# Regrouping split fp32 matmul passes in the feed-forward input and gate/branch stages: two units over four PSUM banks, and one unit over two

## The chip, the cores and the metric

The kernel runs on one NeuronCore of a Trainium2 chip, in one launch. The metric is the device time of one execution in microseconds. A change of this kernel's time by under 0.2% (4.1 us) can hardly be told from none.

## What is computed

A sequence of 256 tokens of width 1024 goes through one first block (a recurrent and an attention mixer and a mixture of 32 experts) and then through two layers of a second block. The stages that matter here are those of the second block, cut from the reference:

```python
def swiglu(x, w_in, w_out):
    a, b = jnp.split(x @ w_in, 2, axis=-1)
    return (jax.nn.silu(a) * b) @ w_out
...
for l in range(DEPTH_2):
    x = x + 0.5 * rmsnorm_2(swiglu(rmsnorm_2(x, ffn1_pre_g[l]), w_ffn1_in[l], w_ffn1_out[l]), ffn1_post_g[l])
    h = rmsnorm_2(x, mix_pre_g[l])
    ...
    branch = jnp.einsum('blmc,mcd->blmd', ys, w_branch[l])
    gates = jax.nn.sigmoid((gate + b_gate[l]).reshape(bsz, L, N_BRANCH, D_MODEL))
    y = jnp.sum(gates * branch, axis=2) @ w_out[l]
    x = x + rmsnorm_2(y, mix_post_g[l])
    x = x + 0.5 * rmsnorm_2(swiglu(rmsnorm_2(x, ffn2_pre_g[l]), w_ffn2_in[l], w_ffn2_out[l]), ffn2_post_g[l])
```

The inner width of the feed-forward part is 2816, that is 22 tiles of 128. All data is fp32.

## The kernel before, in words

**Split products.** A weight unit is 1024 KB: 128 partitions by 2048 words. TensorE multiplies fp32 words in the rounded form fp32r; to keep accuracy, each operand is split into a rounded high part and a low part (the rest), and three products are summed: high by high, high by low, low by high. ScalarE writes the high part of a unit (`unit_hi`, L1610) into one of four buffers `whi_r`; VectorE writes the low part in place into the unit's slot of the ring (`unit_lo`, L1617) and raises `unit_lo`; TensorE waits for that count in `unit_parts` (L1621). In the text, "lo of in.15" is this VectorE instruction for unit in.15.

**Two lengths of pass.** Where the moving operand holds the high and the low columns of all 256 tokens side by side, one pass of 512 columns does high by high and high by low at once (a long pass), and one of 256 columns does low by high (a short pass). One job is one PSUM bank with 8 long and 8 short passes (K is 8 tiles of 128): one long, eight short, seven long. A unit of the input matrix has two jobs, `a` and `b` (the gate column and the up column of one tile).

**The feed-forward stage** (`ffn_tensor`, L1740) runs four times: `f1` and `f2` in each of two layers. Units in.0 and in.1 are multiplied unsplit (`whole_half`, L1694); in.2 to in.21 are split and go through `wide_columns` (L1648, passes on L1655, L1657, L1659); 11 output units follow (L1764). Behind each input unit, ScalarE and VectorE read its two banks: ScalarE copies the upper half of a bank (L1810) and applies SiLU (L1813), VectorE adds the lower half (L1891), multiplies, and splits the result. In their programs, the split of unit i+1 of the split units (in.i+3 in iteration i) stands ahead of the reading of in.i (L1797 to L1813, L1877 to L1896), so both engines do them in that order.

**What sets the order.** Eight banks are dealt out to jobs in a fixed round (`LAYER_JOBS`); `f1` leaves out one bank ahead of each of the units in.4, in.6, ... in.16 (`SKIPPED`). `B.claim` makes TensorE wait until the job that had the bank before was read. Weights come through a ring of six slots by one queue of SyncE in order (`load_units`, L543): each load waits until the unit that held the slot before is given back, which for an input unit is when its job `b` is filled (`given_back`). The slots follow the units round, with one exception, unit 15 of a layer, which is in.15 of `f1`:

```python
TWICE = 15
LAYER_SLOTS = [i % SLOTS if i < TWICE else 0 if i == TWICE else (i - 1) % SLOTS for i in range(len(LAYER_UNITS))]
```

So in.15 of `f1` is loaded into slot 0 behind in.12, three units earlier, and in.19 behind in.15, four earlier; every other unit of `f1` takes the slot of a unit at least six earlier.

**The gate and branch units** at the end of the mixer: 13 of them a layer (`WIDE`) go through `wide_end` (L1663), with the same one, eight and seven passes for each of two banks (L1674, L1676, L1678).

Of the kernel before, what the change touches and what calls it, by code (L numbers as in the profile page):

```python
# [8 lines left out]
P = 128  # L9
T = 256  # L10
TT = T // P
D = 1024
KT = D // P
# [22 lines left out]
FT = FF // P  # L36
# [26 lines left out]
WHOLE_UNITS = 2  # L63
# [356 lines left out]
def split(ap, n):  # L420

    return ap.rearrange("p (n b) -> p n b", n=n)
# [1172 lines left out]
def passes_of(stationary, moving):  # L1595

    return ((stationary[0], moving[0]), (stationary[0], moving[1]), (stationary[1], moving[0]))


def sofar(f, n):  # L1600

    return n if f == "f2" else 0
# [18 lines left out]
def unit_parts(pe, m, U, F, f, names, j, his, k):  # L1621

    pe.wait_ge(*F.at("unit_lo", SPLIT_BEFORE[f] + j + 1))
    return [v.rearrange("p (k n) -> p k n", k=k) for v in (his[j % len(his)], m.ring_r[U.slot(names[j])])]
# [20 lines left out]
    return mm  # L1645


def wide_columns(pe, B, ps, jobs, parts, both):  # L1648


    for c, job in enumerate(jobs):
        B.claim(pe, job)
        bank = ps[B.bank(job)]
        hi, lo = [w[:, :, c * P:(c + 1) * P] for w in parts]
        pe.matmul(bank[:], hi[:, 0, :], both[:, 0, :], start=True, stop=False)  # L1655
        for k in range(KT):
            pe.matmul(bank[:, 0:T], lo[:, k, :], both[:, k, 0:T], start=False, stop=False)  # L1657
        for k in range(1, KT):
            mm = pe.matmul(bank[:], hi[:, k, :], both[:, k, :], start=False, stop=k == KT - 1)  # L1659
        mm.then_inc(B.full(job), 1)  # L1660


def wide_end(pe, B, ps, jobs, parts, both, first):  # L1663


    for c, job in enumerate(jobs):
        B.claim(pe, job)
        bank = ps[B.bank(job)][:]
        hi, lo = [w[:, :, c * P:(c + 1) * P] for w in parts]
        if len(both[0].shape) == 4:  # L1670
            halves = bank.rearrange("p (h t n) -> p h t n", h=2, t=TT)
        else:
            halves = split(bank, 2)
        pe.matmul(halves, hi[:, 0, :], both[0], start=True, stop=False)  # L1674
        for k in range(KT):
            pe.matmul(halves[:, first], lo[:, k, :], both[k][:, first], start=False, stop=False)  # L1676
        for k in range(1, KT):
            mm = pe.matmul(halves, hi[:, k, :], both[k], start=False, stop=k == KT - 1)  # L1678
        mm.then_inc(B.full(job), 1)


def whole_half(pe, B, U, ps, m, job, unit, t, ready=None, between=None):


    pe.wait_ge(*U.landed(unit))
    w = m.ring[U.slot(unit)].rearrange("p (k n) -> p k n", k=KT)
    for c in range(2):
        if between and c == 1:
            between()
        out = ps[B.bank(job)][:, c * T + t * P:c * T + (t + 1) * P]  # L1690
        for k in range(KT):
            if ready and c == 0 and k % 2 == 0:
                pe.wait_ge(*ready[k // 2])
            mm = pe.matmul(out, w[:, k, c * P:(c + 1) * P], m.hfull[:, k, t * P:(t + 1) * P], start=k == 0,  # L1694
                           stop=k == KT - 1)
    if t == TT - 1:
        mm.then_inc(B.full(job), 1)


def ffn_unit_names(f):  # L1700
    return [n for n, _ in ffn_units(f)]


def ffn_split_names(f):
    return ffn_unit_names(f)[WHOLE_UNITS:]
# [11 lines left out]
def turn_half(pe, B, ps, m, F, f, t):  # L1717

    pe.wait_ge(*rows_ready(F, f, t))
    for i in range(4):  # L1720
        job = f"{f}.n.{i}"
        if t == 0:
            B.claim(pe, job)
        for k in range(2):
            mm = pe.transpose(ps[B.bank(job)][:, k * T + t * P:k * T + t * P + P],
                              m.xn[:, t, (2 * i + k) * P:(2 * i + k + 1) * P], m.c["ident"])
        mm.then_inc(F["turned"] if t == 0 else B.full(job), 1)
# [12 lines left out]
def ffn_tensor(pe, m, ps, B, U, F, f):  # L1740

    units = ffn_unit_names(f)
    split_units = ffn_split_names(f)
    jobs = [f"{f}.in.{i}" for i in range(WHOLE_UNITS)]

    turn_half(pe, B, ps, m, F, f, 0)
    B.claim(pe, jobs[0])
    whole_half(pe, B, U, ps, m, jobs[0], units[0], 0,
               [F.at(("whole", "whole_act")[i % 2], FFN_BEFORE[f] + i // 2 + 1) for i in range(4)])
    B.claim(pe, jobs[1])  # L1750
    whole_half(pe, B, U, ps, m, jobs[1], units[1], 0, None, lambda: turn_half(pe, B, ps, m, F, f, 1))
    whole_half(pe, B, U, ps, m, jobs[0], units[0], 1, [B.drained(f"{f}.n.{i}") for i in range(4)])
    whole_half(pe, B, U, ps, m, jobs[1], units[1], 1)
    pe.wait_ge(*F.at("x_lo", FFN_BEFORE[f] + TT))
    for i in range(WHOLE_UNITS, FT):
        parts = unit_parts(pe, m, U, F, f, split_units, i - WHOLE_UNITS, m.whi_r, KT)
        wide_columns(pe, B, ps, [f"{f}.in.{i}.{n}" for n in "ab"], parts, m.both_r)

    def out_matmuls(parts, kk, n, t):
        job = f"{f}.out.{n}.{t}"  # L1760
        turns = passes_of([x[:, kk, t * P:(t + 1) * P] for x in (m.hid_r, m.hidlo_r)],
                          [w[:, kk % 2, n * 512:(n + 1) * 512] for w in parts])
        for q, (x, w) in enumerate(turns):
            mm = pe.matmul(ps[B.bank(job)][:], x, w, start=kk + q == 0, stop=kk == FT - 1 and q == 2)  # L1764
        return mm

    for n in range(2):
        for t in range(TT):
            B.claim(pe, f"{f}.out.{n}.{t}")
    held_from = FT // 2 - HELD_UNITS  # L1770
    for i in range(held_from):
        parts = unit_parts(pe, m, U, F, f, split_units, FT + i - WHOLE_UNITS, m.whi_r, 2)
        for kk in (2 * i, 2 * i + 1):
            pe.wait_ge(*F.at("ffn_hid", sofar(f, FT) + kk + 1))
            for n in range(2):
                for t in range(TT):
                    mm = out_matmuls(parts, kk, n, t)
        mm.then_inc(U.parts_sem, 1)

    held = [unit_parts(pe, m, U, F, f, split_units, FT + i - WHOLE_UNITS, m.whi_r, 2) for i in range(held_from, FT // 2)]  # L1780
    pe.wait_ge(*F.at("ffn_hid", sofar(f, FT) + FT))
    for t in range(TT):
        for n in range(2):
            for i in range(held_from, FT // 2):
                for kk in (2 * i, 2 * i + 1):
                    mm = out_matmuls(held[i - held_from], kk, n, t)
                if (t, n) == (1, 1) and i < FT // 2 - 1:
                    mm.then_inc(U.parts_sem, 1)
            mm.then_inc(B.full(f"{f}.out.{n}.{t}"), 1)
# [203 lines left out]
def mix_tensor(pe, m, ps, B, U, F):  # L1993
# [265 lines left out]
    def end_columns(name, b, i, held):  # L2259

        job = f"{name}.{b}.{i}"
        if is_wide(name, b, i):
            parts = unit_parts(pe, m, U, F, "end", END_SPLIT, END_SPLIT.index(job), m.ehi_r, KT)
            if name == "g":
                wide_end(pe, B, ps, end_jobs(name, b, i), parts, m.mboth_r, 0)
            else:
                wide_end(pe, B, ps, end_jobs(name, b, i), parts, m.yboth_r[b - 1], 1)
            return
        B.claim(pe, job)
        parts = unit_parts(pe, m, U, F, "end", END_SPLIT, END_SPLIT.index(job), m.ehi_r, KT)  # L2270
        split_columns(pe, B, ps, job, parts, held)
# [886 lines left out]
def build(nc, x, const, first, second, layer, post, post2, normf, w_first, w_experts, w_layers, out):  # L3158
    with ExitStack() as ctx:
# [216 lines left out]
        @block.tensor  # L3376
        def _(pe):
            pe.sem_inc(parts, LAYER_PARTS)
            first_tensor(pe, m, ps, B1, U1, F)
            moe_tensor(pe, m, ps, F, M, experts_landed)  # L3380
            keep_clock(pe, m, ps[GATE], 8)
            for l in range(LAYERS):
                B, U, G = layer_parts(l)
                pe.wait_ge(layer_loads, l * 16 + 16)
                ffn_tensor(pe, m, ps, B, U, G, "f1")
                mix_tensor(pe, m, ps, B, U, G)
                ffn_tensor(pe, m, ps, B, U, G, "f2")
                close(G)
# [166 lines left out]
```

## Time and profile before

| | |
|---|---|
| median of 3 runs | 2065.85 us (2065.59 to 2068.99) |
| span of the profiled execution | 2065.9 us |
| its own time beside the span | the page gives the span alone; it is 0.05 us from the median |
| TensorE matmuls busy | 1909.0 us, 92%, 11974 instructions |
| weight loads busy (beside the matmuls) | 1529.2 us, 74% |
| VectorE busy | 1163.1 us, 56% |
| ScalarE busy | 897.5 us, 43% |
| mean granted TensorE clock | 0.968 of full speed |

The first 590 us are the first block and its experts; the second block takes the rest, and there TensorE is busy throughout. In the rows further down, PE is TensorE's matmuls, DVE VectorE, ACT ScalarE, SPq SyncE's issue of transfers; a number in square brackets is idle time of the engine just before the instruction and, behind the arrow, what ended it.

### The profile page before, as it was taken

Reading aid. Unit: us, or ns where it says so; the run is one execution under the profiler, and the core shown is the slowest. Engines: PE = TensorE matmul, PEld = TensorE weight load, DVE = VectorE, ACT = ScalarE, POOL = GpSimd, SP = SyncE. Lnnn points to the kernel's source line nnn. Section 1 sums busy time; section 2 is a strip of 40 time slices with the busy share of each in tenths; the row PEclk is TensorE's granted clock in tenths of the full one; section 3 lists DMA queues with packets and bytes.
Section 4 is the critical chain, followed back from the end, with each engine's and each line's share of the span. In section 5 each row is a group of like instructions: output and inputs, shape, how many; then the busy total and the mean of one; then the engine's idle time right before and its main releaser. Section 6 shows DMA issues by size and latency. Waiting matters only on the chain.

```text
span 2065.9 us, 29171 instructions
## 1 busy us (share of the span) xinstructions
PE 1909.0 (92%) x11974; PEld 1529.2 (74%) x11974; DVE 1163.1 (56%) x1632; ACT 897.5 (43%) x1338; POOL 43.8 (2%) x99
## 2 busy tenths in 40 slices
PE   8998666766689999999999999999999999999998
PEld 8983222212168888999988988888888999889887
DVE  5761111100056756568876776476674779766763
ACT  5531000000044544568653654454444677645542
POOL 0010000000010000000000000000000000000000
PEclk9999888888799999999999999999999999999999
DMA  8489999999983655534444555445555434455552
GB/s 329 181 329 388 425 428 426 426 427 426 427 352 128 256 187 184 185 122 144 153 171 176 206 187 199 163 165 215 193 183 183 164 123 154 147 180 207 185 194 90
DMA packets 58001, 486.00 MB, mean 235 GB/s; under 512 B 6464, under 2 KB 6464, under 8 KB 7712
## 3 DMA queue, kind: packets, MB, share of 16 engines
q1 hardware_dynamic: 56736, 476.24, 60.6%
q0 software_dynamic: 1152, 8.16, 1.0%
q8 instruction: 82, 1.34, 0.3%
q14 instruction: 31, 0.25, 0.0%
HBM read 483.33 MB, written 1.05 MB: 234 GB/s over the span
## 4 chain that ended last, share of the span: by engine, by line
PE 77%; DMA 18%; ACT 1%; DVE 1%; issue 1%; SPq 0%; POOL 0%; DVEq 0%; ACTq 0%; POOLq 0%
DMA ring<-in_w_experts 16%; PE bank L1644 16%; PE bank L1659 12%; PE bank L1764 11%; PE bank L2022 8%; PE bank L1657 7%; PE bank L1678 4%; PE bank L1694 3%; PE bank L1676 2%; DMA work<-in_w_experts 2%; PE bank L1655 2%; PE bank L1479 1%; PE bank L1127 1%; ACT work L2508 1%; PE bank L1674 1%; PE bank L2229 1%
## 5 line engine op out<-in xcount | busy, mean ns | idle before, releaser
L1617 DVE TENSOR_TENSOR ring_parts<-ring,work_parts 128x2048 fp32r<-128x2048 f32 x168 | 384.5, 2291 | 184.5 <-ACT work_parts L1610 155.1
L1610 ACT ACTIVATE work_parts<-ring 128x2048 fp32r<-128x2048 f32 x118 | 224.9, 1911 | 105.5 <-PE bank L1764 76.7
L1659 PE MATMUL bank<-work_parts 128*128 128x512 f32 x840 | 213.2, 393 | 0.0
L1644 PE MATMUL bank<-pair_parts,ring_parts 128*128 128x256 f32 x672 | 189.9, 283 | 0.0
L1657 PEld LDWEIGHTS bank<-work_parts,ring_parts 128*128 128x128 f32 x1280 | 174.6, 190 | 12.3
L1657 PE MATMUL bank<-work_parts,ring_parts 128*128 128x256 f32 x1280 | 178.5, 282 | 0.0
L1659 PEld LDWEIGHTS bank<-work_parts 128*128 128x128 f32 x840 | 150.1, 189 | 26.2
L1764 PE MATMUL bank<-work_parts 128*128 128x512 f32 x512 | 161.5, 389 | 0.0
L1617 DVE TENSOR_TENSOR ring_parts<-ring,columns_parts 128x2048 fp32r<-128x2048 f32 x56 | 128.3, 2290 | 53.0 <-ACT columns_parts L1610 25.1
L1405 DVE TENSOR_TENSOR work<-work,bank 128x512 f32<-128x512 f32 x8 | 5.5, 688 | 251.8 <-PE bank L1479 251.8
L1479 PE MATMUL bank<-work 128*32 128x512 f32 x512 | 85.5, 804 | 61.6 <-DMA work<-in_w_experts 61.6
L1644 PE MATMUL bank<-pair_parts,work_parts 128*128 128x256 f32 x768 | 139.6, 284 | 0.0
L1764 PE MATMUL bank<-ring_parts,work_parts 128*128 128x512 f32 x352 | 136.9, 389 | 0.0
L1644 PEld LDWEIGHTS bank<-pair_parts,ring_parts 128*128 128x128 f32 x672 | 128.3, 191 | 0.0
L1479 PE MATMUL bank<-ring,work 128*32 128x512 f32 x512 | 77.4, 715 | 47.7 <-DMA ring<-in_w_experts 47.5
L1644 PEld LDWEIGHTS bank<-pair_parts,work_parts 128*128 128x128 f32 x768 | 119.5, 191 | 1.5 <-issue 1.3
L1764 PEld LDWEIGHTS bank<-work_parts 128*128 128x128 f32 x512 | 96.1, 188 | 20.0
L1479 PEld LDWEIGHTS bank<-work 128*32 128x32 f32 x512 | 16.5, 129 | 126.8 <-DMA work<-in_w_experts 95.0
L1813 ACT ACTIVATE work<-work 128x256 f32<-128x256 f32 x80 | 33.4, 418 | 147.8 <-DVE work L1891 147.8
L1479 PEld LDWEIGHTS bank<-ring,work 128*32 128x32 f32 x512 | 14.7, 121 | 105.8 <-DMA ring<-in_w_experts 57.5
L1644 PE MATMUL bank<-pair_parts,columns_parts 128*128 128x256 f32 x448 | 82.0, 285 | 0.0
L1891 DVE TENSOR_TENSOR rows<-rows,bank 128x256 f32<-128x256 f32 x80 | 33.7, 422 | 83.8 <-ACT rows L1810 83.8
(451 smaller groups left out, 3713.3 us busy)
## 6 DMA issues: line engine op xcount, KB each, us to landing
ring<-in_w_layers SPq DMA_DIRECT2D x242, 1024.0 KB, 4.9
work<-in_w_experts SPq DMA_DIRECT2D x42, 2048.0 KB, 36.2
ring<-in_w_experts SPq DMA_DIRECT2D x36, 1024.0 KB, 23.2
ring<-in_w_experts SPq DMA_DIRECT2D x14, 2048.0 KB, 37.4
work<-in_w_experts SPq DMA_DIRECT2D x20, 1024.0 KB, 10.1
ring<-in_w_first SPq DMA_DIRECT2D x16, 1024.0 KB, 7.9
tail<-in_w_experts SPq DMA_DIRECT2D x7, 2048.0 KB, 40.5
columns<-in_w_experts SPq DMA_DIRECT2D x8, 1024.0 KB, 42.0
```

The source lines that it names most:

```text
L1479: mm = pe.matmul(ps[bank][rows_of(e), :], m.hc[:, k, rows_of(e)], w[:, e, :], start=k == 0, stop=k == KT - 1)
L1610: act.activation(his[j % len(his)], m.ring[U.slot(names[j])], ACT.Copy).then_inc(F["unit_hi"], 1)
L1617: dve.tensor_tensor(m.ring_r[slot], m.ring[slot], his[j % len(his)].bitcast(F32), ALU.subtract).then_inc(F["unit_lo"], 1)
L1644: mm = pe.matmul(out, w, x, start=k + n == 0, stop=k == KT - 1 and n == 2)
L1655: pe.matmul(bank[:], hi[:, 0, :], both[:, 0, :], start=True, stop=False)
L1657: pe.matmul(bank[:, 0:T], lo[:, k, :], both[:, k, 0:T], start=False, stop=False)
L1659: mm = pe.matmul(bank[:], hi[:, k, :], both[:, k, :], start=False, stop=k == KT - 1)
L1676: pe.matmul(halves[:, first], lo[:, k, :], both[k][:, first], start=False, stop=False)
L1678: mm = pe.matmul(halves, hi[:, k, :], both[k], start=False, stop=k == KT - 1)
L1694: mm = pe.matmul(out, w[:, k, c * P:(c + 1) * P], m.hfull[:, k, t * P:(t + 1) * P], start=k == 0, stop=k == KT - 1)
L1764: mm = pe.matmul(ps[B.bank(job)][:], x, w, start=kk + q == 0, stop=kk == FT - 1 and q == 2)
L2022: mm = pe.matmul(ps[B.bank(job)][:], x, w, start=kk + n == 0, stop=kk == KT - 1 and n == 2)
```

## The change

`wide_columns` becomes `wide_pair`: it takes two input units at a time. First all the parts of both units are waited for and four banks are claimed; then come four long passes (the first of each bank), the 32 short passes of all four banks, and seven long passes for each bank in turn. `wide_end` does the same with the two banks of one unit: two long passes, 16 short ones, 14 long ones. The number of passes, their operands and the programs of the other engines stay as they are.

```diff
-def wide_columns(pe, B, ps, jobs, parts, both):
+def wide_pair(pe, B, ps, jobs, parts, both):
+    for job in jobs:
+        B.claim(pe, job)
+    banks = [ps[B.bank(job)] for job in jobs]
+    hi, lo = [[parts[i // 2][n][:, :, i % 2 * P:(i % 2 + 1) * P] for i in range(len(jobs))] for n in range(2)]
+    for i in range(len(jobs)):
+        pe.matmul(banks[i][:], hi[i][:, 0, :], both[:, 0, :], start=True, stop=False)
+    for i in range(len(jobs)):
+        for k in range(KT):
+            pe.matmul(banks[i][:, 0:T], lo[i][:, k, :], both[:, k, 0:T], start=False, stop=False)
+    for i, job in enumerate(jobs):
+        for k in range(1, KT):
+            mm = pe.matmul(banks[i][:], hi[i][:, k, :], both[:, k, :], start=False, stop=k == KT - 1)
+        mm.then_inc(B.full(job), 1)
...
 def wide_end(pe, B, ps, jobs, parts, both, first):
...
+    for job in jobs:
+        B.claim(pe, job)
...
+    for c in range(2):
+        pe.matmul(halves[c], hi[c][:, 0, :], both[0], start=True, stop=False)
+    for c in range(2):
+        for k in range(KT):
+            pe.matmul(halves[c][:, first], lo[c][:, k, :], both[k][:, first], start=False, stop=False)
     for c, job in enumerate(jobs):
         for k in range(1, KT):
-            mm = pe.matmul(halves, hi[:, k, :], both[k], start=False, stop=k == KT - 1)
+            mm = pe.matmul(halves[c], hi[c][:, k, :], both[k], start=False, stop=k == KT - 1)
         mm.then_inc(B.full(job), 1)
...
-    for i in range(WHOLE_UNITS, FT):
-        parts = unit_parts(pe, m, U, F, f, split_units, i - WHOLE_UNITS, m.whi_r, KT)
-        wide_columns(pe, B, ps, [f"{f}.in.{i}.{n}" for n in "ab"], parts, m.both_r)
+    for i in range(WHOLE_UNITS, FT, 2):
+        parts = [unit_parts(pe, m, U, F, f, split_units, j - WHOLE_UNITS, m.whi_r, KT) for j in (i, i + 1)]
+        wide_pair(pe, B, ps, [f"{f}.in.{j}.{n}" for j in (i, i + 1) for n in "ab"], parts, m.both_r)
```

On TensorE, units in.14 and in.15 of `f1` stand before as four jobs, each with its own wait (the lo of in.14 in the first row, that of in.15 in the seventh; `work_parts` and `ring_parts` hold the high and low parts, `bank4` to `bank7` are the jobs' banks):

```order
L1655 MATMUL bank4<-work_parts 128x512 [waits bank4_read,b_unit_lo]
L1657 MATMUL bank4<-work_parts,ring_parts 128x256 x8
L1659 MATMUL bank4<-work_parts 128x512 x7
L1655 MATMUL bank5<-work_parts 128x512 [waits bank5_read]
L1657 MATMUL bank5<-work_parts,ring_parts 128x256 x8
L1659 MATMUL bank5<-work_parts 128x512 x7
L1655 MATMUL bank6<-work_parts 128x512 [waits bank6_read,b_unit_lo]
L1657 MATMUL bank6<-work_parts,ring_parts 128x256 x8
L1659 MATMUL bank6<-work_parts 128x512 x7
L1655 MATMUL bank7<-work_parts 128x512 [waits bank7_read]
```

In the changed kernel the same two units are one group, whose first row holds all the waits, the lo of in.15 and bank 7 (which in.12.a had before) among them:

```order
L1656 MATMUL bank4<-work_parts 128x512 [waits bank5_read,bank6_read,bank4_read,bank7_read,b_unit_lo]
L1656 MATMUL bank5<-work_parts 128x512
L1656 MATMUL bank6<-work_parts 128x512
L1656 MATMUL bank7<-work_parts 128x512
L1659 MATMUL bank4<-work_parts,ring_parts 128x256 x8
L1659 MATMUL bank5<-work_parts,ring_parts 128x256 x8
L1659 MATMUL bank6<-work_parts,ring_parts 128x256 x8
L1659 MATMUL bank7<-work_parts,ring_parts 128x256 x8
L1662 MATMUL bank4<-work_parts 128x512 x7
```

The wait for in.15 moved from half way through the two units to their start, and bank 5, which filled second of four after 16 long and 16 short passes, now fills after 18 long and 32 short ones. The group of in.12 and in.13 ahead of it has the banks 7, 0, 1 and 2 in the same order:

```order
L1656 MATMUL bank7<-work_parts,columns_parts 128x512 [waits bank0_read,bank1_read,bank7_read,bank2_read,b_unit_lo]
L1656 MATMUL bank0<-work_parts,columns_parts 128x512
L1656 MATMUL bank1<-work_parts 128x512
L1656 MATMUL bank2<-work_parts 128x512
L1659 MATMUL bank7<-work_parts,ring_parts 128x256 x8
L1659 MATMUL bank0<-work_parts,ring_parts 128x256 x8
```

Here bank 0 is in.12.b, whose filling gives in.12's slot back; it moved behind the short passes of in.13.

## Rows read from the trace of the kernel before

**Rows 1.** The page, chain that ended last, shares of the span by engine

```profile
PE 77%; DMA 18%; ACT 1%; DVE 1%; issue 1%; SPq 0%; POOL 0%; DVEq 0%; ACTq 0%; POOLq 0%
```

**Rows 2.** Stretches, first-layer f1 inputs: us, busy (instructions) by engine, clock, DMA

```profile
610.00:720.00 110.00, 110.00 (x631) 96.74 (x630) 77.95 (x111) 52.50 (x73) 0.00 (x0) 1.00 0.51 190
```

**Rows 3.** The chain in order of time: start us, us to the next piece, what

```profile
711.09 0.23 PE bank L1655
711.32 0.95 PE bank L1657 x8
712.27 1.61 PE bank L1659 x7
...
719.47 54.41 PE bank L1764 x240
```

**Rows 4.** The same chain over the whole span, a run of short passes

```profile
1109.95 5.75 PE bank L1644 x48
```

**Rows 5.** Timeline of PE, first long passes behind 48 short ones: start us, us, what

```profile
1115.54 0.40 PE L2022 MATMUL bank<-work_parts 128*128 128x512 f32 x1
...
1117.16 0.39 PE L2022 MATMUL bank<-ring_parts,work_parts 128*128 128x512 f32 x1
```

**Rows 6.** Timeline of PE, first passes of in.14 and in.15, f1, first layer

```profile
674.62 0.39 PE L1655 MATMUL bank<-work_parts 128*128 128x512 f32 x1
...
680.20 0.39 PE L1655 MATMUL bank<-work_parts 128*128 128x512 f32 x1
```

**Rows 7.** Timeline of DVE, ACT and SyncE's queue, splitting in.14, in.15 and in.16

```profile
660.27 2.29 DVE L1617 TENSOR_TENSOR ring_parts<-ring,work_parts 128x2048 fp32r<-128x2048 f32 x1
...
669.22 22.67 SPq L543 DMA_DIRECT2D ring<-in_w_layers  x8
674.07 1.92 ACT L1610 ACTIVATE work_parts<-ring 128x2048 fp32r<-128x2048 f32 x1 [10.04 <-DMA ring<-in_w_layers]
...
676.02 2.29 DVE L1617 TENSOR_TENSOR ring_parts<-ring,work_parts 128x2048 fp32r<-128x2048 f32 x1 [10.29 <-ACT work_parts L1610]
678.23 0.41 DVE L1891 TENSOR_TENSOR work<-work,bank 128x256 f32<-128x256 f32 x1
...
681.20 2.29 DVE L1617 TENSOR_TENSOR ring_parts<-ring,columns_parts 128x2048 fp32r<-128x2048 f32 x1
```

**Rows 8.** The same in the second layer: load of in.15, VectorE's read of in.12.a

```profile
1404.00 1.92 SPq L543 DMA_DIRECT2D ring<-in_w_layers  x4
...
1413.12 0.41 DVE L1891 TENSOR_TENSOR work<-work,bank 128x256 f32<-128x256 f32 x1
```

**Rows 9.** Timeline, f2 of the first layer: lo of in.21 and its first pass

```profile
1245.44 2.29 DVE L1617 TENSOR_TENSOR ring_parts<-ring,work_parts 128x2048 fp32r<-128x2048 f32 x1
...
1259.78 0.39 PE L1655 MATMUL bank<-work_parts 128*128 128x512 f32 x1
```

**Rows 10.** Timeline, start of f1: lo of in.3 and the first pass of in.2

```profile
603.27 2.29 DVE L1617 TENSOR_TENSOR ring_parts<-ring,work_parts 128x2048 fp32r<-128x2048 f32 x1 [0.39 <-ACT work_parts L1610]
...
607.49 0.48 PE L1655 MATMUL bank<-work_parts 128*128 128x512 f32 x1
```

**Rows 11.** Timeline, second unit of wide_end: its lo and its first pass

```profile
1037.77 2.28 DVE L1617 TENSOR_TENSOR ring_parts<-ring,work_parts 128x2048 fp32r<-128x2048 f32 x1
...
1042.75 0.39 PE L1674 MATMUL bank<-pair_parts,work_parts 128*128 128x512 f32 x1
```

**Rows 12.** Timeline of PE in the experts, passes ahead of and behind an idle time

```profile
556.65 1.07 PE L1479 MATMUL bank<-ring,work 128*32 128x512 f32 x8 [0.47 <-DMA ring<-in_w_experts]
561.53 3.64 PE L1479 MATMUL bank<-work 128*32 128x512 f32 x16 [3.82 <-DMA work<-in_w_experts]
```

**Rows 13.** Stretches around idle times, columns as in rows 2

```profile
360.20:368.20 8.00, 6.84 (x32) 1.21 (x32) 0.00 (x0) 0.00 (x0) 0.00 (x0) 0.50 1.00 426
...
588.50:591.20 2.70, 0.00 (x1) 0.00 (x0) 1.51 (x2) 1.84 (x4) 2.34 (x6) 1.00 1.03 428
591.30:598.00 6.70, 6.68 (x59) 6.47 (x60) 4.50 (x5) 2.94 (x5) 2.88 (x7) 1.00 0.95 383
...
556.70:557.70 1.00, 1.00 (x8) 0.10 (x8) 0.00 (x0) 0.00 (x0) 0.00 (x0) 1.00 0.88 377
561.60:565.10 3.50, 3.50 (x16) 0.53 (x16) 0.00 (x0) 0.00 (x0) 0.00 (x0) 0.50 1.00 426
```

More of the change, by code:

```diff
@@ L1645, in column_half @@
     return mm
-def wide_columns(pe, B, ps, jobs, parts, both):
-    for c, job in enumerate(jobs):
+def wide_pair(pe, B, ps, jobs, parts, both):
+    for job in jobs:
         B.claim(pe, job)
-        bank = ps[B.bank(job)]
-        hi, lo = [w[:, :, c * P:(c + 1) * P] for w in parts]
-        pe.matmul(bank[:], hi[:, 0, :], both[:, 0, :], start=True, stop=False)
+    banks = [ps[B.bank(job)] for job in jobs]
[3 more added lines that the diff above has]
+    for i in range(len(jobs)):
@@ L1656, in wide_columns @@
         for k in range(KT):
-            pe.matmul(bank[:, 0:T], lo[:, k, :], both[:, k, 0:T], start=False, stop=False)
+            pe.matmul(banks[i][:, 0:T], lo[i][:, k, :], both[:, k, 0:T], start=False, stop=False)
+    for i, job in enumerate(jobs):
         for k in range(1, KT):
-            mm = pe.matmul(bank[:], hi[:, k, :], both[:, k, :], start=False, stop=k == KT - 1)
+            mm = pe.matmul(banks[i][:], hi[i][:, k, :], both[:, k, :], start=False, stop=k == KT - 1)
         mm.then_inc(B.full(job), 1)
@@ L1663, in wide_end @@
 def wide_end(pe, B, ps, jobs, parts, both, first):
-    for c, job in enumerate(jobs):
[L1667 to L1676, printed above, removed]
+    for job in jobs:
+        B.claim(pe, job)
@@ new lines, in wide_end @@
+    banks = [ps[B.bank(job)][:] for job in jobs]
+    if len(both[0].shape) == 4:
+        halves = [bank.rearrange("p (h t n) -> p h t n", h=2, t=TT) for bank in banks]
+    else:
+        halves = [split(bank, 2) for bank in banks]
+    hi, lo = [[w[:, :, c * P:(c + 1) * P] for c in range(2)] for w in parts]
+    for c in range(2):
[3 more added lines that the diff above has]
+            pe.matmul(halves[c][:, first], lo[c][:, k, :], both[k][:, first], start=False, stop=False)
```

## The prediction

> **What bounds the kernel now.** I read the chain that ended last first: 77% of the span is TensorE [rows 1], and behind the experts it is nearly all. The table by stretches then shows the stage that the change touches: in 110 us of `f1`'s input units TensorE is busy for all 110.00, at clock 1.00, while VectorE has 77.95 and ScalarE 52.50 [rows 2]. So a microsecond taken from TensorE's order there is gained, and one added as a wait is lost; the other engines matter only where they come too late.
>
> **What the regrouping saves.** In the chain one job stands as three pieces, 0.23 us for its first long pass, 0.95 for the eight short ones and 1.61 for the other seven long ones: 2.79 us [rows 3]. Undisturbed, long passes follow each other every 54.41 / 240 = 0.2267 us [rows 3] and short ones every 5.75 / 48 = 0.1198 [rows 4]. Eight of each would be 1.814 + 0.958 = 2.772. So each change from short to long and back costs 0.02 us: the seven long passes take 1.61 where 7 x 0.2267 is 1.587, and the short ones win a little back. Is that price one of the change, or of the number of short passes? Behind 48 short passes the first seven long ones take 1117.16 - 1115.54 = 1.62 us [rows 5], no more than behind eight. So it is one price a change, and I take 0.020.
>
> The change leaves one where four stood in a pair, in 10 pairs of each of 4 stages: 40 x 3 x 0.020 = 2.4 us. In `wide_end` one is left where two stood, 26 units: 0.5 us. Together **-2.9 us**, bounds 0 and -2.9. The number of passes and weight loads stays, so nothing else of TensorE's own work changes.
>
> The Trainium skill, "TensorE: Matmul & The Clock Gate", section "Back-to-back issue gap", gives N / 2.4 + 2.5 ns for a warm pass, whatever stands ahead of it; by it (an estimate, 216 and 109 ns) regrouping would be worth nothing, and my sum would come out 2.9 us higher. The rows, 227 and 120 ns with 20 ns a change, do not agree with it, and they decide.
>
> **What the regrouping delays.** A pair takes 4 x 2.794 - 3 x 0.020 = 11.11 us. Two things move in it. The lo of its second unit is now wanted at the start, 5.59 us sooner. And its first unit's job `b` fills later: 4 x 0.227 + 32 x 0.120 + 14 x 0.227 + 0.02 = 7.94 us from the start where it was 5.59. On that filling wait the load into the unit's ring slot and the next high part in its buffer. For each place I ask whether the lo still comes in time.
>
> - *Regular units.* The lo of in.14 was done at 660.27 + 2.29 = 662.56 and wanted at 674.62 [rows 6, 7]: 12.06 us early. In `f2` that of in.21 was done at 1247.73 and wanted at 1259.78 [rows 9], 12.05. Less 5.59 and 2.35, some 4.1 us are left: no wait.
> - *First pair of a stage.* The lo of in.3 ends at 605.56, the first pass of in.2 starts at 607.49 [rows 10]: 1.93 us to spare, and nothing ahead of it moves. No wait.
> - *wide_end.* A unit's second bank fills when it did, its first one after 9 long and 16 short passes, 3.96 us instead of 2.79. The least time to spare I found is 1042.75 - 1040.05 = 2.70 us for the second unit [rows 11]. No wait.
> - *in.15 of f1.* Here it breaks. Its load takes the slot of in.12, and goes out at 669.22, when in.12.b has just filled. ScalarE, idle for 10.04 us, splits off the high part at 674.07, VectorE, idle for 10.29, the low part at 676.02, and behind that reads in.12.a from 678.23 to 678.64 [rows 7]. From filling to that end it is 9.42 us. Before, in.15 was wanted at 680.20 [rows 6], 1.9 us after its lo. Now in.15 is in one pair with in.14. Its pair starts, at the earliest, when VectorE has read in.12.a too: in the changed order the first row waits for bank 7, and that was in.12.a's.
>
> From the start of the pair of in.12 and in.13: in.12.b is filled after 7.94 + 0.16 (a long pass is 389 ns long where the next follows after 227, rows 6); the chain of 9.42 ends at 17.52; with 0.05 for the semaphore it is 17.57. TensorE wants to go on at 11.11. **It waits 6.5 us**, and everything behind it with it. In the second layer the load goes out at 1404.00 and the read of in.12.a ends at 1413.53 [rows 8], 9.53 us: the same wait. Two waits: +13.0 us. The bounds: 6.1 each if bank 7 were no matter (the lo alone), 6.8 if issue and landing slip a little.
>
> What comes late next? VectorE turned a unit round in 681.20 - 676.02 = 5.18 us when it had to catch up [rows 7], 10.36 for a pair of 11.11. So it catches up by 0.75 us a pair, and the pairs of in.16, in.18 and in.20 find their lo ready, with about 1 us to spare. in.19 is loaded behind in.15, which fills at the end of its pair; 9.2 us of load and splits fit into the 11.11 of the pair between.
>
> **The clock behind the wait.** A dense stage has no idle of this length. In the experts, TensorE stood still for 3.82 us and was then at 0.50, half clock (1.2 GHz), for the 3.5 us that follow; 16 passes took 3.64 us, where 8 at 1.00 took 1.07 [rows 12, 13]: 1.82 against 1.07. Elsewhere 8.0 us behind an idle were at half clock. After the 2.75 us at 588.5 the clock stayed at 1.00 [rows 13]. The wait here is longer than all of these, so I take the row with 3.5 us: 3.5 x (1 - 1.07 / 1.82) = 1.4, **+2.8 us** for two waits. Bounds: 0, and 8.0 x 0.41 = 3.3 each. The same page of the Trainium skill, section "HAM oscillation", warns of idle gaps between bursts of matmuls, behind which a burst starts throttled; the trace agrees (0.50 behind 3.82 us). By it the change is worse than its wait alone.
>
> **The sum:** -2.9 + 13.0 + 2.8 = +12.9 us. The profiled execution has a span of 2065.9, and the median of the runs is 2065.85, so nothing is to be put between them: **2078.8 us**, 0.6% slower.
>
> **The rivals.**
> - *The wait without the clock.* If the clock stays up, or is back as TensorE starts, it is 2065.9 - 2.9 + 13.0 = 2076.0. For it speaks the 2.75 us idle without a loss; against it the 3.82 us with one.
> - *No wait: the gain stands.* If the load of in.15 did not hang on in.12.b, or its splits were done 6.5 us earlier, only the regrouping would be left: 2063.0, not slower, though within 0.2%. It decides at 11.11 us between the filling of in.12.b (at 8.1) and the end of VectorE's read: under 3.0 us for load and two splits. Against it, the three alone took 4.85, 1.92 and 2.29 us [rows 7].
> - *The waits come back.* The four banks of a pair now fill 6.3, 7.9, 9.5 and 11.1 us behind its start, where one filled every 2.79. If ScalarE and VectorE, which pass each unit to and fro, needed over 11.11 us for a pair, every pair would wait; at 11.6 it were 0.5 x 36 = 18 us more, 2097. Against it stand the 10.36 us. In a milder form the pairs of in.16 to in.20, with 1 us to spare, wait 1 us each: +3 a layer, 2085.
>
> **How the numbers follow.** Forecast 0.70, wait without clock loss 0.14, no wait 0.05, waits that come back 0.08, the rest 0.03. The predicted time is that of the forecast. The range goes from the shorter waits without clock loss and the full gain (2 x 6.1 - 2.9 = +9.3, so 2075) to one wait with 8.0 us at half clock, one with 3.5 and no gain from regrouping (13.0 + 3.3 + 1.4 = +17.7, so 2084). It leaves out the no-wait case and most of the returning waits. Under 0.2% (4.1 us) a change is hardly told from none here. Faster by more than that needs over 4.1 us where regrouping has at most 2.9: 0.02. Within it lies the no-wait case: 0.05. Slower: 0.93.
>
> **What would show it.** In the changed profile, `f1` of each layer has one gap of 6 to 7 us on TensorE, ahead of the first pass of in.14 (L1656), about 67 us behind the start of in.2, ended by VectorE (the split on L1617, or the read of a bank); behind it some us at clock 0.50. The load of in.15 goes out about 2.1 us later. The nine other pairs start every 11.11 us instead of 11.17, and `f2`, without a gap, is some 0.6 us shorter. No such gap, or several of them, would make the prediction wrong; so would a pair of 11.17 us for the first term.

## The result and the profile after

The changed kernel takes 2080.54 us (median of 5 runs, 2079.88 to 2081.52), the kernel before 2067.28 beside it (5 runs): ratio 1.0065, 95% interval 1.0055 to 1.0076. It is slower by 13.3 us. The span of its profiled execution is 2078.8 us, 1.74 us less than that execution's own time.

The table of waits of TensorE, second block (microseconds in all, times, longest), shows what is new:

```profile
PE bank L1656 <- DVE work L1897: 13.0, 2, 6.6
PE bank L1731 <- DVE rows L1938: 1.2, 2, 0.6
```

L1656 is the row of first passes of a pair, L1897 VectorE's addition that reads a bank. Two waits, one a layer; the kernel before has none there. The second row was there before as well, with other line numbers.

The chain in order of time, `f1` of the first layer, shows where (start, time to the next piece, what):

```profile
650.95 0.91 PE bank L1656 x4
651.86 3.83 PE bank L1659 x32
655.69 6.37 PE bank L1662 x28
662.07 0.91 PE bank L1656 x4
662.97 3.83 PE bank L1659 x32
666.81 3.21 PE bank L1662 x14
670.02 0.02 issue
670.04 4.78 DMA ring<-in_w_layers
...
674.89 1.92 ACT work_parts L1610
676.81 0.02 issue
676.84 2.29 DVE ring_parts L1617
679.13 0.34 DVE work L1897
679.47 0.14 issue
679.61 2.04 PE bank L1656 x4
681.65 5.09 PE bank L1659 x32
686.75 6.37 PE bank L1662 x28
693.12 0.91 PE bank L1656 x4
```

A pair is 0.91 + 3.83 + 6.37 = 11.11 us, where four jobs of 2.79 [rows 3] are 11.16. Then the chain leaves TensorE in the middle of the pair of in.12 and in.13, behind the first 14 long passes, which fill in.12's banks, and goes over the load of in.15, its two splits and the read of in.12.a, the instructions of [rows 7]. TensorE ends its pair meanwhile and stands:

```profile
679.61 2.04 PE L1656 MATMUL bank<-work_parts 128*128 128x512 f32 x4 [6.43 <-DVE work L1897]
...
692.96 0.61 PE L1656 MATMUL bank<-work_parts,columns_parts 128*128 128x512 f32 x2
```

That is the timeline of PE; the next pair starts 692.96 - 679.61 = 13.35 us later, not 11.11. Its first four long passes take 2.04 us of the chain instead of 0.91, and the 32 short ones 5.09 instead of 3.83. The table by stretches says why (the stretch, its us, busy us (instructions) of PE, of PEld, the weight loads, and of DVE, ACT and POOL, then the clock, the busy share of the DMA engines and GB/s):

```profile
606.24:673.10 66.86, 66.86 (x387) 58.95 (x385) 44.78 (x64) 29.24 (x41) 0.00 (x0) 1.00 0.41 142
679.70:684.40 4.70, 4.70 (x18) 4.31 (x19) 3.95 (x6) 2.56 (x4) 0.00 (x0) 0.50 0.37 157
684.50:692.90 8.40, 8.40 (x47) 7.33 (x47) 6.41 (x12) 5.65 (x8) 0.00 (x0) 1.00 0.01 2
1422.00:1425.10 3.10, 3.10 (x11) 2.71 (x12) 2.36 (x5) 2.54 (x4) 0.00 (x0) 0.50 0.54 230
1425.20:1434.50 9.30, 9.30 (x55) 8.23 (x54) 7.45 (x12) 5.23 (x7) 0.00 (x0) 1.00 0.01 2
```

Behind the wait TensorE runs at half clock (1.2 GHz, 0.50) for 4.8 us in the first layer and 3.2 in the second, and at 1.00 behind that; up to the wait it had 1.00 too. The two idle times are nearly alike (6.43 and 6.55 us); why the half clock is shorter in the second layer is left open.

**Where the 12.9 us of the two spans lie**, from the starts of the passes (first pass of in.2 to the first of the output units, and the 13 units of `wide_end`), in us:

| | before | after | difference |
|---|---|---|---|
| experts and before, up to in.2 of the first f1 | 607.49 | 606.24 | -1.25 |
| f1, first layer | 111.82 | 120.06 | +8.24 |
| f1, second layer | 111.82 | 119.48 | +7.66 |
| f2, both layers | 223.64 | 222.46 | -1.18 |
| wide_end, both layers | 145.48 | 144.98 | -0.50 |

The first row is no effect of the change: the start of in.2 lay between 606.2 and 611.6 us in the profiles of this study, whatever the kernel. By its own stages the change costs +14.2 us. What the table leaves out is 0.1 us shorter. In the kernel before, the first layer's `f1` is read from 607.49 [rows 10] to this row of the timeline of PE:

```profile
719.31 0.39 PE L1764 MATMUL bank<-work_parts 128*128 128x512 f32 x1
```

and in the changed kernel between these two:

```profile
606.24 0.71 PE L1656 MATMUL bank<-work_parts 128*128 128x512 f32 x2
...
726.30 0.39 PE L1770 MATMUL bank<-work_parts 128*128 128x512 f32 x1
```

### The profile page after: what moved, and what is told of

It is laid out like the page before. It is cut to its first block, busy times and chain, and to the rows that moved or that the text cites. A ratio compares the mean times of both kernels' runs of the same rounds, so it can differ in the third digit from the quotient of the medians.

```text
span 2078.8 us, 29215 instructions
## 1 busy us (share of the span) xinstructions
PE 1908.1 (92%) x11974; PEld 1531.0 (74%) x11974; DVE 1165.9 (56%) x1632; ACT 892.1 (43%) x1338; POOL 43.7 (2%) x99
## 3 DMA queue, kind: packets, MB, share of 16 engines
HBM read 483.33 MB, written 1.05 MB: 233 GB/s over the span
## 4 chain that ended last, share of the span: by engine, by line
PE 76%; DMA 19%; DVE 2%; ACT 2%; issue 1%; SPq 0%; POOL 0%; DVEq 0%; ACTq 0%; POOLq 0%
DMA ring<-in_w_experts 16%; PE bank L1644 16%; PE bank L1662 12%; PE bank L1770 11%; PE bank L2028 8%; PE bank L1659 7%; PE bank L1684 4%; PE bank L1700 3%; PE bank L1681 2%; DMA work<-in_w_experts 2%; PE bank L1656 2%; PE bank L1479 1%; PE bank L1127 1%; ACT work L2514 1%; PE bank L1678 1%
## 5 line engine op out<-in xcount | busy, mean ns | idle before, releaser
L1617 DVE TENSOR_TENSOR ring_parts<-ring,work_parts 128x2048 fp32r<-128x2048 f32 x168 | 384.7, 2291 | 192.8 <-ACT work_parts L1610 163.7
L1662 PE MATMUL bank<-work_parts 128*128 128x512 f32 x840 | 197.5, 390 | 0.0
L1662 PEld LDWEIGHTS bank<-work_parts 128*128 128x128 f32 x840 | 156.4, 188 | 31.7
L1659 PEld LDWEIGHTS bank<-work_parts,ring_parts 128*128 128x128 f32 x1280 | 161.0, 194 | 3.4
L1659 PE MATMUL bank<-work_parts,ring_parts 128*128 128x256 f32 x1280 | 161.7, 285 | 0.0
L1770 PE MATMUL bank<-work_parts 128*128 128x512 f32 x512 | 161.6, 389 | 0.0
L1617 DVE TENSOR_TENSOR ring_parts<-ring,columns_parts 128x2048 fp32r<-128x2048 f32 x56 | 128.2, 2290 | 53.1 <-ACT columns_parts L1610 25.2
L1770 PEld LDWEIGHTS bank<-work_parts 128*128 128x128 f32 x512 | 96.1, 188 | 19.9
L2028 PE MATMUL bank<-work_parts,pair_parts 128*128 128x512 f32 x256 | 80.8, 390 | 0.0
```

The source lines that it names most:

```text
L1617: dve.tensor_tensor(m.ring_r[slot], m.ring[slot], his[j % len(his)].bitcast(F32), ALU.subtract).then_inc(F["unit_lo"], 1)
L1659: pe.matmul(banks[i][:, 0:T], lo[i][:, k, :], both[:, k, 0:T], start=False, stop=False)
L1662: mm = pe.matmul(banks[i][:], hi[i][:, k, :], both[:, k, :], start=False, stop=k == KT - 1)
L2028: mm = pe.matmul(ps[B.bank(job)][:], x, w, start=kk + n == 0, stop=kk == KT - 1 and n == 2)
```

## The experiments

The stage times in this section are read as in the table above; "f1" without a layer is the first one.

### The slot of in.15: e1_slot and e6_slot_before

Both kernels with the ring's extra use of slot 0 moved out of the split input units:

```diff
-TWICE = 15
+TWICE = 27
```

The changed kernel with it:

> The changed kernel with one number changed: the ring's extra use of slot 0 falls to unit 27 of a layer (the output unit out.5 of f1, behind out.2) instead of unit 15 (in.15 behind in.12). Theory (the whole loss is the load of in.15 coming late): both gaps of 6.4 to 6.6 us ahead of in.14 and the half clock behind them go; all ten pairs of every stage start 11.11 us apart; about 2.9 us faster than the kernel before, 0.14%, span some 2063 us; out.5 is not late, by about 1.6 us. Rival (the pairs' bunched outputs keep ScalarE and VectorE late): gaps stay somewhere in f1 and the time stays within 3 us of the changed kernel's, some 2078.

Measured: 2064.26 us (median) against 2068.40, ratio 0.9984, interval 0.9976 to 0.9993; span 2062.9. No wait on L1656 is left in the table of waits, whose longest rows are now the old ones:

```profile
PE bank L1731 <- DVE rows L1938: 1.2, 2, 0.6
PE bank L1644 <- DVE ring_parts L1617: 0.8, 2, 0.4
```

Timeline of PE in the same kernel: start of the first `f1`, the place where the changed one stood, end of the first `f1`:

```profile
607.39 0.71 PE L1656 MATMUL bank<-work_parts 128*128 128x512 f32 x2
...
674.17 1.07 PE L1656 MATMUL bank<-work_parts 128*128 128x512 f32 x4
675.08 4.00 PE L1659 MATMUL bank<-work_parts,ring_parts 128*128 128x256 f32 x32
678.91 6.54 PE L1662 MATMUL bank<-work_parts 128*128 128x512 f32 x28
685.28 0.62 PE L1656 MATMUL bank<-work_parts,columns_parts 128*128 128x512 f32 x2
...
718.62 0.39 PE L1770 MATMUL bank<-work_parts 128*128 128x512 f32 x1
```

The pair of in.14 and in.15 starts at 674.17 and the next 11.11 us later. All four stages take 111.23 us, 0.59 less than before, and `wide_end` 72.49 a layer instead of 72.74. So the regrouping gives 4 x 0.59 + 2 x 0.25 = 2.9 us, and the whole loss of the changed kernel hangs on that one load. By the medians this version is 0.16% faster than the kernel before, which alone is hardly to be told from none; the stages of the trace show the gain.

The kernel before with the same line:

> The kernel before, with the extra use of slot 0 at unit 27 of a layer as in the run e1_slot, and nothing else. Theory (the gain of e1_slot is the regrouping's alone): no stage changes, 111.82 us from the first pass of in.2 to the first of the output units in f1, and the time is that of the kernel before within 0.1%. Rival (the late load of in.15 cost the kernel before something too): f1 gets shorter by up to 1 us a layer.

Measured: ratio 1.0002, interval 0.9993 to 1.0011; f1 111.83 and 111.82 us. The slot alone gives nothing; the late load of in.15 was hidden in the kernel before.

### Moving the wait: e8_slot16 and e9_slot17

```diff
-TWICE = 15
+TWICE = 16
```

> The changed kernel with the extra use of slot 0 at unit 16 (in.16 behind in.12, and so in.19 behind in.16, three units). Theory (a wait arises where the second unit of a pair is loaded behind the first unit of the pair ahead): no gap ahead of in.14; one gap ahead of in.18, of 6.1 to 6.6 us, with half clock behind it; f1 takes 119.5 to 120 us as in the changed kernel. Rival (the wait belongs to the pair of in.14 and in.15 for another reason): the gap stays ahead of in.14.

Measured (one run): the long wait moved to in.18, and its length nearly stayed, 6.2 and 6.3 us (timeline of PE, first layer); in front of in.16 a short one of 0.5 and 0.7 us came up, for a bank, which was not expected:

```profile
685.24 0.71 PE L1656 MATMUL bank<-work_parts,columns_parts 128*128 128x512 f32 x2 [0.54 <-DVE work L1897]
...
702.81 2.05 PE L1656 MATMUL bank<-work_parts 128*128 128x512 f32 x4 [6.20 <-DVE ring_parts L1617]
```

f1 takes 120.9 and 120.0 us, the first 0.9 over what was expected. Here the wait ends with the split itself (L1617), since `f1` leaves out no bank ahead of in.18, and the pair's banks are long free.

With 17 in the same place:

> The changed kernel with the extra use of slot 0 at unit 17 (in.17 behind in.12, and in.19 behind in.17, the last unit of the pair ahead). Theory: in.19 can be loaded only when the pair of in.16 and in.17 has ended, so load and splits lie bare: a gap of 9.2 to 9.6 us ahead of in.18 in place of 6.5, half clock behind it; f1 takes 122 to 123 us. Rival (only the order of the queue or the banks decide, not the distance to the slot's last unit): a gap of 6.5 us or less.

Measured (one run); timeline, first layer, the load, the splits and the pass that waits:

```profile
699.14 2.74 SPq L543 DMA_DIRECT2D ring<-in_w_layers  x5
704.19 1.91 ACT L1610 ACTIVATE work_parts<-ring 128x2048 fp32r<-128x2048 f32 x1 [13.76 <-DMA ring<-in_w_layers]
706.13 2.29 DVE L1617 TENSOR_TENSOR ring_parts<-ring,work_parts 128x2048 fp32r<-128x2048 f32 x1 [14.00 <-ACT work_parts L1610]
...
708.53 2.05 PE L1656 MATMUL bank<-work_parts 128*128 128x512 f32 x4 [9.42 <-DVE ring_parts L1617]
```

The load goes out as the pair of in.16 and in.17 ends, and TensorE stands 9.4 us (9.3 in the second layer); f1 takes 122.6 and 122.3. The wait follows the distance to the slot's last unit, as the theory has it.

### The clock behind the wait: e2_filled

```diff
+        if f == "f1" and i == 14:
+            pe.wait_ge(*B.drained("f1.in.10.b"))
+            ready = unit_parts(pe, m, U, F, f, split_units, i - WHOLE_UNITS, m.whi_r, KT)
+            for k in range(26):
+                pe.matmul(ps[B.bank("f1.in.10.b")][:], ready[0][:, 0, 0:P], m.both_r[:, k % KT, :], start=True, stop=True)
```

> The changed kernel with 26 long passes (5.9 us) of no use to the result, into a bank that nobody holds, while TensorE waits ahead of in.14 in f1. Theory (the stretch at half clock is a loss of its own behind the wait): the wait stays, TensorE goes on with in.14 at the same time, but at clock 1.00, and the pair of in.14 and in.15 takes 11.11 us instead of 13.35 and 12.65; 3.8 us less than the changed kernel, some 2075 to 2076. Rival (the longer pair comes from the late splits of its neighbours, not from the clock): the pair stays over 12.5 us and the time where it was.

Measured: the clock stays at 1.00 over the wait and the pair behind it, and that pair takes 11.20 us in both layers (stretches of the first, columns as above):

```profile
677.90:684.40 6.50, 5.98 (x27) 4.63 (x25) 2.62 (x2) 2.23 (x3) 0.00 (x0) 1.00 1.00 423
684.50:695.60 11.10, 11.10 (x64) 9.85 (x65) 8.53 (x13) 6.26 (x11) 0.00 (x0) 1.00 0.17 70
```

f1 takes 117.96 us where the changed kernel takes 120.06, and 118.09 where it takes 119.48: the half clock cost 2.1 + 1.4 = 3.5 us. Over the regrouped stage without a wait (111.23) the wait alone is then 6.7 and 6.9. The whole time says less: the median is 2080.75 where 2075 to 2076 was expected, ratio 1.0053, interval 1.0038 to 1.0069, which overlaps that of the changed kernel; in its profile the experts took some 5 us longer. The stages show it, the medians don't.

### Taking the pair apart: e7_apart and e10_from14

```diff
-        parts = [unit_parts(...) for j in (i, i + 1)]
-        wide_pair(...)
+        for js in ((i,), (i + 1,)) if f == "f1" and i == 14 else ((i, i + 1),):
+            parts = [unit_parts(...) for j in js]
+            wide_pair(...)
```

> The changed kernel, with in.14 and in.15 of f1 as two groups of one unit instead of one pair. Theory: in.14 starts with no wait; in.12.b still fills 2.1 us later than in the kernel before, which takes the 1.9 us that in.15 had to spare, so TensorE waits some 0.5 us ahead of in.15, no half clock; f1 takes 111.23 + 0.06 + 0.5 = 111.8 us and the whole some 2064 us. Rival (the wait is the bank of in.12.a and not the split, or the bunched outputs): the wait is 0.9 us or more, or moves to a later pair.

Measured: ratio 1.0052, interval 1.0037 to 1.0068; span 2078.8. The expected 2064 was wrong. Timeline of PE:

```profile
681.76 0.70 PE L1656 MATMUL bank<-work_parts 128*128 128x512 f32 x2 [0.91 <-DVE work L1898]
682.30 2.07 PE L1659 MATMUL bank<-work_parts,ring_parts 128*128 128x256 f32 x16
684.22 3.36 PE L1662 MATMUL bank<-work_parts 128*128 128x512 f32 x14
692.12 0.69 PE L1656 MATMUL bank<-work_parts,columns_parts 128*128 128x512 f32 x2 [4.55 <-DVE work L1898]
```

0.91 us ahead of in.15 (the bank of in.12.a, claimed at the unit's start, not only its split), then 4.55 ahead of the pair of in.16 and in.17, and a lower clock behind that (mean 0.58 from 692.2 to 696.0; the pair takes 12.70 us). f1 takes 118.7 and 118.8 us. I had overlooked that all units behind the late load have little to spare. In the kernel before, VectorE turns them round in 5.18 us where TensorE takes 5.59 [rows 7], so from 1.9 us at in.15 [rows 6, 7] the spare time grows by 0.4 a unit. A pair asks for 5.59. If in.14 and in.15 don't wait, the next pair does.

The same edit with `i >= 14`, so that no pair follows in `f1`:

> The changed kernel, with pairs in f1 only up to in.12 and in.13; from in.14 on, each unit of f1 is a group of its own. Theory (behind the late load of in.15 every unit of f1 has less to spare than the 5.59 us by which a pair wants its second unit sooner): the 0.9 us ahead of in.15 that the run e7_apart showed stay, the 4.55 us ahead of in.16 go, no half clock; f1 takes 111.23 + 0.08 + 0.95 = 112.3 us, and the whole is within 0.1% of the kernel before. Rival (the waits come from the two engines' lag after the first six pairs, whatever follows): waits of 4 us or more stay behind in.15.

Measured: ratio 0.9999, interval 0.9990 to 1.0008. The 0.92 stays, another 0.56 for a bank comes ahead of in.16, and nothing behind it; no half clock:

```profile
680.39 0.70 PE L1656 MATMUL bank<-work_parts 128*128 128x512 f32 x2 [0.92 <-DVE work L1898]
...
686.75 0.70 PE L1656 MATMUL bank<-work_parts,columns_parts 128*128 128x512 f32 x2 [0.56 <-DVE rows L1898]
```

f1 takes 113.3 us, 1.0 more than expected: the second wait, and 0.25 us by which each wait costs more than the idle that the profile shows (the last pass runs out, and the first one behind a wait takes longer). By the stages the two `f1` lose 2.9 us, more than the 1.7 that `f2` and `wide_end` gain.

### The price of a change of length: e3_alternate, e4_two_changes, e11_twos

The kernel before with other orders of the short (s) and long (L) passes in a bank, where it has L, eight s, seven L. In turn (`wide_columns` shown; `wide_end` alike):

```diff
-        for k in range(KT):
-            pe.matmul(bank[:, 0:T], lo[:, k, :], both[:, k, 0:T], start=False, stop=False)
         for k in range(1, KT):
+            for j in (k - 1, k) if k == KT - 1 else (k - 1,):
+                pe.matmul(bank[:, 0:T], lo[:, j, :], both[:, j, 0:T], start=False, stop=False)
             mm = pe.matmul(bank[:], hi[:, k, :], both[:, k, :], start=False, stop=k == KT - 1)
```

> The kernel before with long and short passes in turn in each bank of both functions (one long, then short, long, short, long and so on; two short ones stand together once, ahead of the last long one), instead of one, eight, seven. Theory of the prediction (each change from short to long and back costs 20 ns): six more changes in each of 212 banks, 0.12 us a bank, +25 us, some 2092. Rival (the price belongs to what a run of short passes leaves behind; a single short one behind a long one takes 113 ns where it takes 120 in a run, and the long one behind it is not slowed): a bank takes 8 x 0.227 + 8 x 0.113 = 2.72 us instead of 2.79, 212 banks, -15 us, some 2052.

Measured: ratio 1.0027, interval 1.0018 to 1.0036; 112.9 us a stage. Neither: +1.05 us a stage where the price of the prediction gives +4.8 and the rival -2.9. Two runs of four, and four runs of two, in `wide_columns` alone:

```diff
+        for g in range(2):
+            for k in range(4 * g, 4 * g + 4):
+                pe.matmul(bank[:, 0:T], lo[:, k, :], both[:, k, 0:T], start=False, stop=False)
+            for k in (range(1, 4), range(4, KT))[g]:
+                mm = pe.matmul(bank[:], hi[:, k, :], both[:, k, :], start=False, stop=k == KT - 1)
```

> The kernel before with two runs of four short passes in each bank of the feed-forward inputs: one long, four short, three long, four short, four long. Theory of the prediction (a fixed price a change, whatever the length of the run): a bank takes 2.81 us instead of 2.79 and a stage of 40 banks 0.8 us longer, 112.8 from the first pass of in.2 to the first of the output units. Rival (the price grows with the run of short passes): two runs of four cost together what one of eight does or less, 112.0 or under.

Measured (one run): 111.96 us a stage, +0.14 and not +0.8, within the rival's 112.0, though two runs of four cost a little more than one of eight and not the same or less. The price is not the same for every change.

```diff
+        for g in range(4):
+            for k in (2 * g, 2 * g + 1):
+                pe.matmul(bank[:, 0:T], lo[:, k, :], both[:, k, 0:T], start=False, stop=False)
+            for k in range(2 * g + 1, min(2 * g + 3, KT)):
+                mm = pe.matmul(bank[:], hi[:, k, :], both[:, k, :], start=False, stop=k == KT - 1)
```

> The kernel before with four runs of two short passes in each bank of the feed-forward inputs: one long, two short, two long and so on. The runs before showed a price per change of 20 ns behind 8, 16 and 32 short passes, 12 behind four, some 7 behind single ones. Theory (the price grows with the run up to about eight): 8 to 10 ns behind two, four of them a bank, a stage of 112.3 to 112.6 us. Rival (two lengths only: a price for runs, another for single ones): 12 ns or more a change, 112.9 us or more.

Measured (one run): 111.56 us a stage (607.13 to 718.69 us in the first), less than the kernel before. Both ideas fell.

## Why the prediction was right

The forecast was 2078.8 us, the median came to 2080.54, inside the range of 2075 to 2084. The mechanism came as it was forecast. That the span of the profile, 2078.8, is the forecast's own number is partly luck, as the terms show. And the forecast was for the time, where the prediction put nothing between span and time: in every run that has both on record, the time is 1.73 to 1.85 us above the span, and the median of three runs that it started from was 1.4 us under that of five.

- **Regrouping, -2.9.** Measured -2.9: in e1_slot alone 4 x 0.59 + 2 x 0.25. Its 20 ns a change held for the runs of 8, 16 and 32 short passes that this change has, as [rows 5] had said for 48. As one price for every change it did not hold: with shorter runs it was 4 to 12 ns (last section). The formula N / 2.4 + 2.5 ns of the Trainium skill, "TensorE: Matmul & The Clock Gate", section "Back-to-back issue gap", is given there for an isolated pass, which the prediction left out. The trace does not agree with it: by it nothing would have been gained, and a pair takes 11.11 us where four jobs took 11.17.
- **The wait, 2 x 6.5.** The pair of in.14 and in.15 started 17.70 and 17.83 us behind the one before instead of 11.11: 6.6 and 6.7. The chain went over the instructions that the prediction named, and ended, as it had it, with the read of in.12.a and not with the split. The load went out 8.14 us behind the start of the pair of in.12 and in.13 (670.04 - 661.90), forecast 8.10; from the read's end to TensorE's next pass the chain has 0.14 us of issue where 0.05 was allowed. e1_slot, e8_slot16 and e9_slot17 show by a removal, a move and a lengthening that the slot is the cause.
- **The half clock, 2 x 1.4.** It was 2.2 and 1.5 by the pair's length, 2.1 and 1.4 by e2_filled. The mechanism was right, the size off: the row chosen had 3.5 us at half clock, here it was 4.8 and 3.2, and a matmul stage bound by passes loses nearly half of it where the experts' row gave 0.41.
- **No other wait.** The pairs of in.16, in.18 and in.20 start 11.11 us apart again. The pair of in.16 starts 3.1 us behind the read that it needs last (689.82 us), and 1.0 us in e2_filled, where the half clock does not hold it back: the "about 1 us" of the prediction. That time is there only because the wait had held TensorE back, as e7_apart shows.

So the terms make 14.2 us by the stages, 1.3 more than forecast, and the experts happened to be 1.25 us shorter in the profile after. The rivals without a wait, without a clock loss and with waits that return each fell by the rows above.

## What to carry to other kernels

A loop that takes two units at a time wants its second unit one unit's time sooner and gives its first one back later, so look for the unit with the least time to spare, not at the usual one: here the usual unit came 12 us early, and the one in the ring slot that comes round after three units 1.9. A wait of some microseconds on TensorE costs more than its own length where the clock falls behind it. In this kernel moving the slot cost nothing and kept the gain; taking one pair apart only moved the wait to the next pair, and taking all from there on apart left short waits that cost more than the regrouping gained.

## What the runs showed of the hardware

Short passes of 256 columns among long ones of 512 have a price that depends on the pattern and does not simply grow with the number of changes. Over the 2.772 us that 8 long and 8 short ones take undisturbed, a bank takes the following, worked out from the stage times (the four stages of a trace agree within 0.05 us), with 0.09 us a stage left out for its first pass (0.48 us long [rows 10], the others 0.39):

| short passes in a run | changes a bank | us over 2.772 a bank | ns a change |
|---|---|---|---|
| 32 (pairs, e1_slot) | 1/4 | 0.0065 | 26 |
| 8 (before) | 1 | 0.021 | 21 |
| 4 (e4_two_changes) | 2 | 0.025 | 12 |
| 2 (e11_twos) | 4 | 0.015 | 4 |
| 1, once 2 (e3_alternate) | 7 | 0.047 | 7 |

From eight up the price is nearly one for a change. In the kernel before it lies in the first five long passes behind a run of eight, which follow each other after some 233, 236, 228, 233 and 231 ns and not after 227; the first short pass behind long ones wins back 7 ns. Why runs of two are the cheapest of the short runs, and cheaper than single ones, is left open; no run took the weight loads and the passes apart. With runs of two the kernel before gains 0.26 us a stage by the trace with no unit wanted sooner, less than half of what pairs give.
